# A mixture-of-experts combine: eight plain-scattered rows per token summed at the end, in place of two scatter-added rows

## The edit

Each token has eight rows in HBM (`parts`), one for each chosen expert, and the scatter writes them without adding; nothing is cleared beforehand, and a scatter no longer waits for the one before it. Which of the eight rows an expert takes is its rank among the token's chosen experts, from a running sum over the mask on VectorE. At the end ten chunks of four rows per token (2 MB each, the last two 1 MB) are loaded into six buffers; VectorE adds three of a token's eight rows to the residual, TensorE adds the other five by products with the identity, and VectorE adds that sum. At the start of the expert stage the first two index searches (`find`) go ahead of the shared expert's products, and the constants' semaphore is raised after the memsets of the gather and scatter buffers. The diff without two hunks of constants and semaphore names:

```diff
@@ -1702,7 +1701,7 @@
 
     sem = m.sem
     m.h_dram = nc.dram_tensor("h_dram", (T, D), F32, kind="Internal").ap()
-    m.sums = nc.dram_tensor("sums_dram", (T * N_SUM, D), F32, kind="Internal").ap()
+    m.parts = nc.dram_tensor("parts_dram", (T * TOPK, D), F32, kind="Internal").ap()
     psb = nc.alloc_sbuf_tensor
     m.xres = psb("xres", [P, TT, D], F32)
     m.pos = psb("pos", [P, TT, NE], F32)
...
@@ -1730,8 +1729,8 @@
         gate = sb("gate", [P, TT, NE], F32)
         rest = sb("rest", [P, TT, NE], F32)
         gsum = sb("gsum", [P, 2, TT], F32)
-        part = m.v[:, :, :].rearrange("p t n -> p (t n)")[:, 2 * T:2 * T + TT * NE].rearrange("p (t e) -> p t e", e=NE)
-        zeros = m.w_dn[:, 2, 1, :]
+        v_rest = m.v[:, :, :].rearrange("p t n -> p (t n)")[:, 2 * T:2 * T + 3 * TT * NE].rearrange("p (a t e) -> p a t e", a=3, e=NE)
+        ranked, fresh, part = v_rest[:, 0], v_rest[:, 1], v_rest[:, 2]
         tok_i = sb("tok_r", [P, 3, TT], I32)
         tok_f = sb("tok_rf", [P, 4, TT], F32)
         cnt = m.t_two[:, :, :, :].rearrange("p j g x -> p (j g x)").rearrange("p (i e) -> p i e", e=NE)
...
@@ -1773,8 +1772,6 @@
                 sp.dma_start(ffn_row[:, :], a["norm_ffn_w"][0].partition_broadcast(P)).then_inc(misc_in, 16)
                 sp.dma_start(w_router[:, :, :], a["w_router"][0].rearrange("(k p) n -> p k n", p=P)).then_inc(misc_in, 16)
                 sp.dma_start(w_dn_s[:, :, :], a["w_down_s"][0].rearrange("(k p) n -> p k n", p=P)).then_inc(ws_dn_in, 16)
-                sp.wait_ge(iota_done, 1)
-                sp.dma_start(m.sums.rearrange("(r p) n -> p r n", p=P), zeros.unsqueeze(1).to_broadcast((P, N_SUM * T // P, D))).then_inc(cleared, 16)
                 for t in range(TT):
                     sp.wait_ge(h_done, t + 1)
                     sp.dma_start(m.h_dram[t * P:t * P + rows(t), :], h_row[0:rows(t), t % 2, :]).then_inc(h_out[t % 2], 16)
...
@@ -1787,8 +1784,6 @@
                 first = registers(nc, mybir.EngineType.SP, m.load_tab, 0, RING_W, 0, NE - 1)
                 for s in range(RING_W - 1):
                     load_gate_up(sp, a, m, first[s], s)
-                    if s == 2:
-                        sp.wait_ge(cleared, 16)
                     load_down(sp, a, m, first[s], s)
                 s = RING_W - 1
                 sp.wait_ge(gu_mm, 2)
...
@@ -1798,10 +1793,12 @@
             @block.gpsimd
             def _(pool):
                 pool.memset(score[:, :, :], 1.0)
-                pool.memset(zeros, 0.0)
+                pool.memset(fresh[:, :, :], 1.0)
                 pool.iota(tok_i[:, 0, :], [[-P, TT]], base=T, channel_multiplier=-1)
                 pool.iota(blk_no[:, :], [[P, TAB // P]], base=0, channel_multiplier=1, allow_small_or_imprecise_dtypes=True)
                 pool.iota(exp_row[:, :], [[1, NE]], base=0, channel_multiplier=0, allow_small_or_imprecise_dtypes=True)
+                pool.drain()
+                pool.memset(fresh[:, :, 0:1], 0.0)
                 pool.drain()
                 pool.sem_inc(iota_done, 1)
 
...
@@ -1886,8 +1883,8 @@
                 dve.tensor_copy(tok_f[:, 0, :], tok_i[:, 1, :])
                 dve.tensor_copy(tok_f[:, 2, :], tok_i[:, 2, :])
                 dve.drain()
-                dve.tensor_scalar(tok_f[:, 1, :], tok_f[:, 0, :], float(N_SUM), None, ALU.mult)
-                dve.tensor_scalar(tok_f[:, 3, :], tok_f[:, 2, :], float(N_SUM), None, ALU.mult)
+                dve.tensor_scalar(tok_f[:, 1, :], tok_f[:, 0, :], float(TOPK), None, ALU.mult)
+                dve.tensor_scalar(tok_f[:, 3, :], tok_f[:, 2, :], float(TOPK), 1.0, ALU.mult, ALU.add)
                 dve.drain()
                 for c in range(3):
                     dve.tensor_copy(m.pick[:, :, :, c], over_experts(tok_f[:, c, :]))
...
@@ -1904,6 +1901,8 @@
                 tt(mask[:, :, :], rest[:, :, :], biased[:, :, :], ALU.is_lt).then_inc(mask_done, 1)
                 dve.drain()
                 tt(gate[:, :, :], score[:, :, :], mask[:, :, :], ALU.mult)
+                dve.tensor_tensor_scan(ranked[:, :, :].rearrange("p t e -> p (t e)"), fresh[:, :, :].rearrange("p t e -> p (t e)"),
+                                       mask[:, :, :].rearrange("p t e -> p (t e)"), 0.0, ALU.mult, ALU.add)
                 dve.drain()
                 dve.tensor_reduce(gsum[:, 0, :], gate[:, :, :], AX.X, ALU.add)
                 (count, n_big, in2, r2, of2, in3, r3, of3, of4, r4, b4, end, order, first, tmp, tmp2) = (cnt[:, i, :] for i in range(16))
...
@@ -2017,13 +2016,7 @@
                 ts(m.use_tab[:, :, 0], order_i[:, :], 1.0, None, ALU.add)
                 ts(m.use_tab[:, :, 1], order_i[:, :], RING_W - 1, None, ALU.bitwise_and)
 
-                dve.tensor_copy(cnt_i[:, 0, :], order)
-                dve.drain()
-                ts(cnt_i[:, 1, :], cnt_i[:, 0, :], N_SUM - 1, None, ALU.bitwise_and)
-                dve.drain()
-                dve.tensor_copy(tmp2, cnt_i[:, 1, :])
-                dve.drain()
-                tt(m.pick[:, :, :, 3], over_experts(tok_f[:, 3, :]), tmp2.unsqueeze(1).to_broadcast((P, TT, NE)), ALU.subtract)
+                tt(m.pick[:, :, :, 3], over_experts(tok_f[:, 3, :]), ranked[:, :, :], ALU.subtract)
                 dve.drain()
                 dve.reciprocal(gsum[:, 1, :], gsum[:, 0, :])
                 dve.tensor_scalar(gate[:, :, :], gate[:, :, :], 2.5, None, ALU.mult)
...
@@ -2160,6 +2153,8 @@
     sem = m.sem
     BF = mybir.dt.bfloat16
     use_tab = m.use_tab[:, :, :].rearrange("o s c -> o (s c)")
+    N_CHUNK = 2 * TT
+    HALF_K = TOPK // 2
     with ExitStack() as scope:
         sb = lambda *args: scope.enter_context(nc.sbuf_tensor(*args))
         w_gu, w_dn, w_in = m.w_gu, m.w_dn, m.w_in
...
@@ -2168,7 +2163,8 @@
         xg = flat(m.kT)[:, 0:2 * D].rearrange("p (b n) -> p b n", b=2)
         ys = flat(m.qT)[:, 0:2 * D].rearrange("p (b n) -> p b n", b=2)
         xgT = flat(m.mixT)[:, 0:2 * KD * P].rearrange("p (b k n) -> p b k n", b=2, k=KD)
-        sums = [w_gu[:, t // 2, t % 2].rearrange("p k n -> p (k n)") for t in range(TT)]
+        chunks = [w_gu[:, s].rearrange("p g k n -> p (g k n)") for s in range(RING_W)] + \
+                 [w_dn[:, 2 * h:2 * h + 2].rearrange("p s j n -> p (s j n)") for h in range(RING_W // 2)]
         sil = sb("sil", [P, DE], F32)
         act_in = sb("act_in", [P, DE], F32)
         aT = sb("aT_e", [P, 2, P], F32)
...
@@ -2192,9 +2188,9 @@
         tr_mm, xT_act, xT_dve = sem("tr_mm_e"), sem("xT_act"), sem("xT_dve")
         gu_mm, silu_done, a_done, aT_mm, aT_done = (sem(x) for x in ("gu_mm", "silu_e", "a_done", "aT_mm", "aT_done"))
         dn_mm, y_act, y_dve, gate_done = (sem(x) for x in ("dn_mm_e", "y_act", "y_dve", "gate_e"))
-        sum_in = [sem(f"sum_in{t}") for t in range(TT)]
+        part_in = [sem(f"part_in{c}") for c in range(RING_W + RING_W // 2)]
         shared_mm, shared_added = sem("shared_mm"), sem("shared_added")
-        sum_done, y_out = sem("sum_done"), sem("y_out")
+        part_mm, part_used, sum_done, y_out = sem("part_mm"), sem("part_used"), sem("sum_done"), sem("y_out")
 
         def loops(eng):
             return registers(nc, eng, m.loop_tab, 3, 1, 1, MAX_LOOPS)[0]
...
@@ -2230,8 +2226,18 @@
                 for u in range(2):
                     sp.wait_ge(gathered[u], all_moves)
                     sp.wait_ge(scattered[u], all_moves)
-                for t in range(TT):
-                    sp.dma_start(sums[t][0:rows(t), :], m.sums[t * P * N_SUM:(t * P + rows(t)) * N_SUM, :].rearrange("(p a) n -> p (a n)", a=N_SUM)).then_inc(sum_in[t], 16)
+                for c in range(N_CHUNK):
+                    t, h = divmod(c, 2)
+                    b = c % len(chunks)
+                    if c >= len(chunks):
+
+                        last_t = (c - len(chunks)) // 2
+                        if h == 0:
+                            sp.wait_ge(part_used, last_t + 1)
+                        sp.wait_ge(part_mm, 2 * last_t + h + 1)
+                    sp.dma_start(chunks[b][0:rows(t), :].rearrange("p (k n) -> p k n", k=HALF_K),
+                                 m.parts[t * P * TOPK:(t * P + rows(t)) * TOPK, :].rearrange("(p k) n -> p k n", k=TOPK)[:, h * HALF_K:(h + 1) * HALF_K, :]
+                                 ).then_inc(part_in[b], 16)
                 for t in range(TT):
                     sp.wait_ge(sum_done, t + 1)
                     dst = o["y_prompt"][0, t * P:(t + 1) * P, :] if t < PT else o["y_sample"].rearrange("b s d -> (b s) d")
...
@@ -2243,14 +2249,13 @@
                 n_loops = loops(ENG.Pool)
                 pool.iota(slots[:, :], [[1, P]], base=0, channel_multiplier=0, allow_small_or_imprecise_dtypes=True)
                 pool.memset(none[:, 0:1], float(T))
-                pool.memset(none[:, 1:2], float(T * N_SUM))
+                pool.memset(none[:, 1:2], float(T * TOPK))
+                pool.memset(xg, 0.0)
+                pool.memset(ys, 0.0)
```

(52 more changed lines are left out.)

## What the kernel has to compute

```python
D_MODEL, N_EXPERTS, TOP_K, D_EXPERT, MOE_BLOCK = 1024, 64, 8, 256, 128   # 512 + 64 tokens

def moe_ffn(h, p):
    score = jax.nn.sigmoid(jnp.dot(h, p['w_router']))
    _, idx = lax.top_k(score + p['router_bias'], TOP_K)
    g = jnp.take_along_axis(score, idx, axis=-1)
    g = ROUTE_SCALE * g / jnp.sum(g, axis=-1, keepdims=True)
    ...
    def body(acc, blk):
        tb, gb, e = blk                       # a block: tokens, gates, one expert
        xb = h[tb]
        a = jax.nn.silu(xb @ w_gate_e[e]) * (xb @ w_up_e[e])
        yb = (a @ w_down_e[e]).astype(jnp.float32)
        return acc.at[tb].add(yb * gb[:, None]), None
    acc, _ = lax.scan(body, jnp.zeros((n_tok, D_MODEL), jnp.float32), (tok_buf, gate_buf, blk_expert))
    shared = (jax.nn.silu(h @ p['w_gate_s']) * (h @ p['w_up_s'])) @ p['w_down_s']
    return acc + shared
```

## The kernel as it stood

| what | value |
| --- | --- |
| time, median of 3 runs | 1592.36 us (1590.36 to 1598.02) |
| the profiled execution's own time, and its span | 1592.36 us, 1590.7 us |
| busy: PE, DVE, ACT, POOL | 1400.5, 650.0, 387.5, 249.7 us |
| DMA queue q1 (loads and stores issued by SyncE) | 381.59 MB, 66.5% of 16 engines' span |
| DMA queue q0 (gathers and scatters issued by GpSimd) | 38.83 MB, 10.1% of 16 engines' span |
| the chain that ended last, largest lines | DMA w_dn 27%, PE ps_gu 9%, PE ps_y 5% |
| scatter to sums_dram | x50, 1599 ns each on POOL |

### Its profile

How to read it: one execution, slowest core, us unless ns; L and a number is a source line. 1 busy time by engine, 2 the same in 40 slices (tenths; PEclk the granted TensorE clock), 3 DMA queues, 4 the chain that set the end, 5 groups by cost and what they waited for, 6 DMA issues and landing times. The chain is left out here.

```text
span 1590.7 us, 30783 instructions
## 1 busy us (share of the span) xinstructions
PE 1400.5 (88%) x10030; PEld 745.5 (47%) x10031; DVE 650.0 (41%) x1883; ACT 387.5 (24%) x1026; POOL 249.7 (16%) x291
## 2 busy tenths in 40 slices
PE   6999799999999999699888777777999989999992
PEld 3445566666667776344543322222333333444441
DVE  1423267776586666244543212212222322333333
ACT  1212264444444344311100111111111111111110
POOL 1000200004363220000011111111111111112120
PEclk9999799999999899989899889888999999999996
DMA  8312599999989799660073999999999999975836
GB/s 299 63 27 63 194 308 296 318 304 303 308 266 306 261 319 344 204 237 27 20 291 142 373 374 391 372 372 380 369 368 354 364 371 358 351 235 186 270 82 195
DMA packets 159803, 424.09 MB, mean 267 GB/s; under 512 B 48113, under 2 KB 50194, under 8 KB 133522
## 3 DMA queue, kind: packets, MB, share of 16 engines
q1 hardware_dynamic: 142912, 381.59, 66.5%
q0 software_dynamic: 14688, 38.83, 10.1%
q10 hardware_dynamic: 2098, 2.35, 0.5%
HBM read 395.25 MB, written 42.11 MB: 275 GB/s over the span
## 5 line engine op out<-in xcount | busy, mean ns | idle before, releaser
L2433 PE MATMUL ps_gu<-ring,mixT 128*32 128x512 f32 (+2 forms) x1664 | 368.2, 640 | 69.2 <-SPq L2223 68.3
L2433 PEld LDWEIGHTS ps_gu<-ring,mixT 128*32 128x32 f32 (+2 forms) x1664 | 126.4, 142 | 306.8 <-issue 269.7
L2450 PE MATMUL ps_y<-w_dn,aT_e 128*32 128x512 f32 (+2 forms) x832 | 175.9, 598 | 4.7 <-DVE aT_e L2367 2.5
L1427 PE MATMUL ps_kT<-ident,ring 128*128 128x128 f32 x1024 | 143.2, 282 | 16.5 <-DVE ring L1093 8.9
L1427 PEld LDWEIGHTS ps_kT<-ident,ring 128*128 128x128 f32 x1024 | 115.3, 145 | 74.8 <-issue 45.9
L2365 DVE TENSOR_TENSOR act_in<-sil,ps_gu 128x256 f32<-128x256 f32 x48 | 20.2, 421 | 302.0 <-ACT sil L2305 302.0
L2258 POOL DMA_INDIRECT kT<-h_dram,idx x50 | 51.8, 1037 | 454.5 <-DVE idx L2337 453.9
L2305 ACT ACTIVATE sil<-ps_gu 128x256 f32<-128x256 f32 x48 | 18.4, 383 | 403.9 <-PE ps_gu L2433 403.9
L1093 DVE COPY ring<-ps_kT 128x512 f32<-128x512 f32 x128 | 87.8, 686 | 42.2 <-PE ps_kT L1427 41.2
L2262 POOL DMA_INDIRECT sums_dram<-qT,sidx x50 | 79.9, 1599 | 149.7 <-DVE qT L2372 138.2
L2450 PEld LDWEIGHTS ps_y<-w_dn,aT_e 128*32 128x32 f32 (+2 forms) x832 | 55.4, 132 | 92.5 <-issue 84.2
(11 more groups left out here) (506 smaller groups left out, 1803.0 us busy)
## 6 DMA issues: line engine op xcount, KB each, us to landing
ring<-in_cache_k SPq DMA_DIRECT2D x256, 256.0 KB
ring<-in_cache_v SPq DMA_DIRECT2D x256, 256.0 KB, 4.5
ring<-in_w_gate_e SPq DMA_DIRECT2D x64, 1024.0 KB
ring<-in_w_up_e SPq DMA_DIRECT2D x64, 1024.0 KB
w_dn<-in_w_down_e SPq DMA_DIRECT2D x64, 1024.0 KB
w_in<-in_w_in SPq DMA_DIRECT2D x8, 1028.0 KB, 17.4
sums_dram<-w_dn SPq DMA_DIRECT2D x1, 4608.0 KB, 19.7
ring<-in_w_out SPq DMA_DIRECT2D x1, 4096.0 KB, 13.1
```

The costliest lines, as they stand in the source:

```text
L1427: last = pe.transpose(ps_kT[:, j % 2, e * PAGE:(e + 1) * PAGE], k_places[n % RING][:, e * DA + j * P:e * DA + (j + 1) * P], m.ident[:, :])
L2433: last = pe.matmul(ps_gu[at, :].rearrange("p (g n) -> p g n", g=2), xgT[:, u, k, at], w_gu[:, place, :, k, :].rearrange("p s g n -> p (s g ...
L2450: last = pe.matmul(ps_y[at, n, :], aT[:, j, at], w_dn[:, place, j, n * 512:(n + 1) * 512].rearrange("p s n -> p (s n)"), start=(j == 0), s ...
```

## Timing with the edit

The kernel now needs 0.81% more time.

The kernel after took 1607.82 us (median of 10 runs, 1597.62 to 1614.09), the kernel before 1593.84 us (median of 10, 1583.79 to 1599.82): a ratio of 1.0081, 95% interval 1.0052 to 1.011. The change made it 14 us slower, by medians, 0.8%, and the whole interval lies above 1. The profiled execution after took 1603.91 us, its span is 1602.2 us, 11.5 us more than before's 1590.7.

A forecast was written before the change was run, and what follows sets the result against it. Transfers were taken to bound the expert stage until about 1320 us, TensorE after that. End +38, cheaper scatter -28 and start +1 summed to +11, so 1603 us, range 1584 to 1630.

The forecast's parts named there:

- The loop is bound by transfers, and the adding scatter takes about twice a gather's time in them: Expert stage, 868 to 1320 us: transfers bound it, scatter-add 1.76 us against gather 0.90; plain scatters save about 28 us.
- the plain scatter priced like a gather: Expert stage: a plain scatter costs what a gather does, 0.90 us for 0.25 MB, so some 25 of 50 us go.
- The gain ends where TensorE takes over: Expert stage after about 1320 us: TensorE bounds it, one step in 12.6 us; a cheaper scatter buys nothing there.
- The end costs +38 us: End of the kernel: +34 for loads, +6 behind the last load, last scatter about 2 us sooner; +38 in all.
- +34 for four times the loads: End: 18.9 MB come in place of 4.7 MB in 11.5 us; four times that is 46 us, so +34.
- the products behind the last load: End: TensorE's last eight products, 7.4 us, stand where VectorE's adds stood; +6 with a slow first stretch of TensorE.
- Each tile's loads take 11 us and more, 46 us in all: End: a tile's ten products take 9.3 us, less than its loads' 11 us; all loads take 46 us.
- The last scatter lands 2 us sooner: Start of the end: the last scatter lands about 2 us sooner than in 6.2 us.
- the start costs 1 us: Start of the expert stage: the constants that now wait for the memsets cost about 1 us.
- The low clock through the end: End: risk of TensorE at the low clock, +20 us.
- The way to a faster kernel: Loop and end: plain scatter below a gather, 2 us latency paid once; -35 meets +32, 1589 us; faster had chance 0.18.

## Afterwards

### Why the prediction was right, and which term was mis-sized

The main cause of the outcome is the end. Reading back and adding eight rows per token in place of two takes 42.2 us more (72.4 against 30.2 us from VectorE's last scaling, behind which only the last scatter and the end stand, to the end of the span), and the cheaper scatter gives back only 31.9 us in the loop over the experts. With half of the bytes loaded the end was 12.2 us shorter, with TensorE adding two in place of five rows per token 6.7 us, and with both cuts (each leaves rows out of the sum) 31.2 us: 41.2 us were left. So loads and products lie side by side, and the two together hold its length.

- **The loop is bound by transfers, and the adding scatter takes about twice a gather's time in them (predicted: -28 us). Right.** It came to -31.9 us. Taking nothing but the adding out of the kernel before made its loop 672.2 us in place of 704.5; putting nothing but the adding (and the clearing that it needs) into the kernel after made its loop 704.8 in place of 672.6. No gain from the ordering of scatters, the second difference of the change, shows: the loops with and without it agree within 0.4 us, where profiles of one and the same loop differ by up to 7 us. One reading was too cautious, the plain scatter priced like a gather, 0.90 us of all engines for 0.25 MB; alone it took 0.64 us. The Trainium skill, "DMA: Bandwidth & Descriptors", section "Rules for kernel authors", says of an accumulating DMA that "The accumulate reads its destination and writes it later". The trace agrees in so far as the adding scatter costs more, 1.76 us against 0.64 us for the same 0.25 MB; it does not show the reading itself.
- **The gain ends where TensorE takes over (allowed for in the -28 us). Right.** From 1100 to 1300 us TensorE was busy for 183.0 of 200 us in the kernel before and for 197.6 in the kernel after. In the stage of one-expert steps both kernels take 12.6 us for a step.
- **The end costs +38 us: +34 for four times the loads, +6 for the products behind the last load, -2 for the last scatter. Right in sum, +42.2 measured; the loads were mis-sized, and came near by luck.** The prediction took 11.5 us as the time of all 4.7 MB that the kernel before loads at its end. That row of the chain is one load, the fourth of five, from its own issue at 1569.86 us on. The first of the five was issued at 1568.5 us, and the fifth, of 64 tokens, at 1570.5; it landed 13.2 us later (the kernel before):

```profile
L2234 SPq DMA_DIRECT2D ring<-sums_dram x5: 332/433/610, 1568.5 to 1570.5; - x5
...
ring<-sums_dram SPq DMA_DIRECT2D x1, 512.0 KB, 13.2
```

So all five took 15.2 us. In the kernel after the first chunk was issued at 1534.6 us and the last at 1564.1; the two of the fifth tile landed 23.7 us after their issue, by the median of the two:

```profile
L2238 SPq DMA_DIRECT2D ring<-parts_dram x8: 319/432/522, 1534.6 to 1564.1; - x8
...
ring<-parts_dram SPq DMA_DIRECT2D x2, 1024.0 KB, 23.7
```

That is about 53 us for all ten, where the prediction had 46: the loads cost about +38 in place of +34. Four times 15.2 us would have been 61; a start that was too small and a factor that was too large offset each other.
- **The products behind the last load: eight, 7.4 us, in the term of +6. Close, but the chain took another way there.** What stands behind the last landing (1583.7 us before, about 1587.8 after) grew from 7.0 to 14.4 us, +7 in place of +6, with ten products in it, 8.74 us. The chain does not pass through that landing. The last load that TensorE waited for was the last chunk of the fourth tile, landed at 1579.3 us; from then on it did 18 products without a pause, 17.6 us (8.83 and 8.74), while the last two chunks came in. The first eight of them were slow, 8.83 us at a granted clock of 0.81, where ten at the full clock took 8.58 us in the kernel with half of the bytes. At the full clock the eight would have taken some 6.9 us, an estimate from these 8.58, and TensorE would have waited for the last chunk, as predicted. In the first stretch of products the granted clock was 0.50, the lower level, 1.2 GHz, after TensorE had stood idle for 12.2 us.
- **Each tile's loads take 11 us and more, 46 us in all. Too short, since the last tile is slower.** With two products per tile in place of five, which takes TensorE out of the way, the last chunk landed 51.8 us after the first issue. The 128-token tiles came at 429 GB/s and the 64-token tile at 193 GB/s, with the transfer engines 0.95 busy. The Trainium skill, "SBUF — State Buffer", section "Door 1: The DMA port swizzle", says that the partitions 0 to 63 reach only half of the ports that transfers have to SBUF; the rate here, 0.45 of the other, agrees.
- **The last scatter lands 2 us sooner, the start costs 1 us. The first is right:** it landed after 3.22 us in place of 6.22. **The second is not shown:** the loop started 1.1 us later, but the weights' first load was already issued 0.5 us later (806.01 against 805.52 us), and in kernels that are alike up to the end of the loop the start lay between 855.3 and 862.1 us.
- **The two risks.** The low clock through the end, +20 us, did not come: TensorE had the full clock from 1555.5 to 1579.3 us. The way to a faster kernel, a plain scatter cheaper than a gather with -35 us in the loop against +32 at the end, began as it said (0.64 against 0.90 us). But the loop gave 31.9 us, as the steps after 1114 us had already come down to TensorE's time, and the end took 42.2.

### What to carry to other kernels

A scatter that adds in HBM can cost the transfer engines far more than a plain one, here 1.76 against 0.64 us for the same 0.25 MB; if transfers bound the loop, this is paid there, and it is read from the queue's time for each MB, not from its MB. Before trading it for partial results that are summed later, price the later sum as a stage of its own: nothing hid it here, at the end of the kernel, and loads and adds must both be cheap, since cutting one of them left the other. And when a row of the chain is scaled up, see first whether it is the whole transfer or one load of several.

### What the runs showed of the hardware that was not expected

- The profile's counts of bytes don't tell an adding scatter from a plain one. With adding and without it, the kernel before has the same two totals, while the time of its q0 from 960 to 1320 us fell from 76.0 us for 19.34 MB to 52.9 us for 20.57 MB (the page of each, first with adding):

```profile
HBM read 395.25 MB, written 42.11 MB: 275 GB/s over the span
```

```profile
HBM read 395.25 MB, written 42.11 MB: 281 GB/s over the span
```

- A plain scatter of 0.25 MB took less of the engines than a gather of as much (0.64 against 0.90 us, one of each in the kernel after and the kernel before).
- The adding scatter is also dearer to issue: 1599 ns of GpSimd's time for each in the kernel before, against 1008 ns for a plain one in the kernel after.
- A transfer into 64 partitions ran at 193 GB/s where one into 128 ran at 429 GB/s, while the transfer engines showed as 0.95 busy: their share alone does not tell the slower one.
